# One inference step of a hybrid decoder on one core: in the mix stage the norm factors move from the operands to the results

### What is the reference?

```python
def rms_norm(x, g):
    xf = x.astype(jnp.float32)
    y = xf * lax.rsqrt(jnp.mean(xf * xf, axis=-1, keepdims=True) + RMS_EPS)
    return (y * g.astype(jnp.float32)).astype(x.dtype)
...
    mixed = jnp.concatenate([rms_norm(ssm_y.astype(x.dtype), lw['g_out_ssm']),
                             rms_norm(attn_o.astype(x.dtype), lw['g_out_attn'])], axis=-1) @ lw['w_out']
    h = x + mixed
    h = h + peer_ffn(rms_norm(h, lw['g_ffn']), lw['peer_w_q'], lw['peer_subkeys'], lw['peer_u'], lw['peer_v'])
```

### What does the change do?

Three edits, all around the mix stage. With r the attention's root mean square (epsilon included):

- The first product takes the attention's half times its gain, but not divided by r, and the recurrence's half multiplied by r. The quotient by r is taken on the results: tiles 0 to 7 are multiplied by 1/r as they leave PSUM (`sq[:, n]` holds the product), and then added to `hT`.
- The second product takes `hT` times the gain `g_ffn`, split into new buffers `y_hi` and `y_lo` as each of the tiles 0 to 7 comes out; tiles 8 to 23 are multiplied by the second 1/rms as they leave PSUM, on VectorE in place of ScalarE. The normalised `h` for the experts (`hn`, `x_hi`, `x_lo`) is made beside tiles 9 to 14, the transposes stand behind tile 16 in place of tile 9.
- Squares are added up by VectorE into one block, and TensorE makes one column sum (two matmuls) of it. ScalarE takes the root straight from PSUM with scale and bias; a one-element root at the end of the sample attention brings its table in early. The first weight load stands ahead of the two gain loads; `w_raw` has three buffers in place of four.

The diff, cut to its core:

```diff
@@ sample_attention_stage, the end of ScalarE's stream
+            nc.scalar.activation(wst[:, 2:3], k.ones[:, 0:1], ACT.Sqrt)
@@ new
+def stepped_products(pe, x, u_hi, u_lo, out, steps, made, counts):
+
+    left = [2 * KD + KD] * 2
+    for part, i in steps:
+        pe.wait_ge(made[part], counts[part][i])
+        for h in range(2):
+            for u in ((u_hi, u_lo) if part == HI else (u_hi,)):
+                first, left[h] = left[h] == 3 * KD, left[h] - 1
+                mm = product(pe, out[:, h, 0:HALF], u[:, i], x[part][:, i, HALF * h:HALF * h + HALF], first, left[h] == 0)
+    return mm
@@ mix_stage
+        total, rms, hn = sq[:, 0], sq[:, KD - 1], sq
+        MADE = [4, 5, 6, 7, 0, 1, 2, 3]
+        FIRST_LO = [4, 5, 6, 7, 0, 1, 2, 3]
@@ scalar
+            def root(n, dim):
+                act.wait_ge(summed, n)
+                nc.scalar.activation(halves(rms), sums, ACT.Sqrt, bias=eps[:, 0:1], scale=1.0 / dim).then_inc(rms_ready, 1)
             for c in range(4):
                 nc.scalar.activation(sq[:, c], k.mixT[:, 4 + c], ACT.Square).then_inc(squared, 1)
+            w_high(0)
+            act.wait_ge(ld, 32)
+            attn_high(0)
+            attn_high(1)
+            act.wait_ge(eps_set, 1)
+            root(1, 512)
+            attn_high(2)
+            attn_high(3)
             for c in range(4):
-                x_high(c, k.mixT)
-            w_high(0)
+                act.wait_ge(ssm_ready, c + 1)
+                nc.scalar.activation(as_r(k.x_hi[:, c]), k.mixT[:, c], ACT.Copy).then_inc(x_hi_made, 1)
             w_high(1)
...
             for n in range(OUT):
                 w_high(n + 2)
                 act.wait_ge(h_ready, n + 1)
+                nc.scalar.activation(as_r(y_hi[:, n]), k.hT[:, n], ACT.Copy, scale=gf[:, n:n + 1]).then_inc(y_hi_made, 1)
                 nc.scalar.activation(sq[:, n], k.hT[:, n], ACT.Square).then_inc(squared, 1)
...
@@ vector
+            dve.wait_ge(squared, 1)
+            add_up(0, 4)
             dve.wait_ge(ld, 32)
+            attn_low(0)
+            attn_low(1)
+            dve.wait_ge(rms_ready, 1)
             for c in range(4):
+                V.tensor_tensor(k.mixT[:, c], k.mixT[:, c], rms, ALU.mult).then_inc(ssm_ready, 1)
+            attn_low(2)
+            attn_low(3)
             for c in range(4):
+                dve.wait_ge(x_hi_made, 5 + c)
+                V.tensor_tensor(as_r(k.x_lo[:, c]), k.mixT[:, c], k.x_hi[:, c], ALU.subtract).then_inc(x_lo_made, 1)
+            inverse(1)
             for n in range(OUT):
                 dve.wait_ge(multiplied, n + 1)
+                v(V.tensor_tensor(halves(sq[:, n]), tile(n)[:, :, 0:HALF], halves(rinv[:]), ALU.mult))
+                V.tensor_tensor(k.hT[:, n], k.hT[:, n], sq[:, n], ALU.add).then_inc(h_ready, 1)
+                dve.wait_ge(y_hi_made, n + 1)
+                V.scalar_tensor_tensor(out=as_r(y_lo[:, n]), in0=k.hT[:, n], scalar=gf[:, n:n + 1], in1=y_hi[:, n],
+                                       op0=ALU.mult, op1=ALU.subtract).then_inc(y_lo_made, 1)
+                if n:
+                    dve.wait_ge(squared, 5 + n)
+                    last = V.tensor_tensor(total, total, sq[:, n], ALU.add)
...
+            inverse(2)
+            for n in range(OUT, ALL):
+                dve.wait_ge(multiplied, n + 1)
+                V.tensor_tensor(halves(k.qp[:, n - OUT]), tile(n)[:, :, 0:HALF], halves(rinv[:]), ALU.mult).then_inc(q_copied, 1)
+                if OUT + 1 <= n < OUT + 5:
+                    for c in (2 * (n - OUT - 1), 2 * (n - OUT - 1) + 1):
+                        V.scalar_tensor_tensor(out=hn[:, c], in0=k.hT[:, c], scalar=gf[:, c:c + 1], in1=rinv[:],
+                                               op0=ALU.mult, op1=ALU.mult).then_inc(hn_ready, 1)
...
@@ tensor
+                elif n == OUT:
+                    steps = [(part, c) for part in (HI, LO) for c in range(KD - 1)] + [(HI, KD - 1), (LO, KD - 1)]
+                    stepped_products(pe, (y_hi, y_lo), *w, steps, (y_hi_made, y_lo_made), (in_order, in_order)).then_inc(multiplied, 1)
+                    column_sums(2)
```

More of the change, by code:

```diff
@@ L1711, in _, with load @@
         def _(sp):
+            def load(n):
+                if n >= RAW:
+                    sp.wait_ge(w_lo_made, n - RAW + 1)
+                sp.dma_start(w_raw[:, n % RAW].rearrange("p i n -> p (i n)"), k.d["w_mix"][n]).then_inc(w_ld[n % RAW], 16)
+            load(0)
             for dst, src in ((ga, k.d["g_out_attn"]), (gf, k.d["g_ffn"])):
                 sp.dma_start(dst[:], src).then_inc(ld, 16)
[L1714 to L1718, removed]
+            for n in range(1, ALL):
+                load(n)
             sp.dma_start(k.subkeys[:], k.d["subkeys"]).then_inc(k.keys_ld, 16)
@@ L1773, in _, with add_up @@
             V = nc.vector
-            def mean_square(dim, n):
-                dve.wait_ge(summed, n)
-                for h in range(2):
-                    v.go(V.tensor_scalar(rinv[:, HALF * h:HALF * h + HALF], ps[:, 6 + h, 0:HALF], 1.0 / dim, EPS, ALU.mult, ALU.add))
-                v.wait()
-                V.reciprocal(rinv[:], rinv[:]).then_inc(ms_ready, 1)
-            def x_low(c, src, n):
-                dve.wait_ge(x_hi_made, n + 1)
-                V.tensor_tensor(as_r(k.x_lo[:, c]), src[:, c], k.x_hi[:, c], ALU.subtract).then_inc(x_lo_made, 1)
+            def add_up(first, count):
+                for c in range(1, count):
+                    dve.wait_ge(squared, first + c + 1)
+                    last = V.tensor_tensor(total, total, sq[:, c], ALU.add)
+                    if c < count - 1:
+                        v(last)
+                last.then_inc(added_up, 1)
@@ L1788, in _, with attn_low, inverse @@
+            def attn_low(c):
+                dve.wait_ge(x_hi_made, c + 1)
+                V.scalar_tensor_tensor(out=as_r(k.x_lo[:, 4 + c]), in0=k.mixT[:, 4 + c], scalar=ga[:, c:c + 1], in1=k.x_hi[:, 4 + c],
+                                       op0=ALU.mult, op1=ALU.subtract).then_inc(x_lo_made, 1)
+            def inverse(n):
+                dve.wait_ge(rms_ready, n)
+                v(V.reciprocal(rinv[:], rms))
+            dve.wait_ge(squared, 1)
+            add_up(0, 4)
             dve.wait_ge(ld, 32)
-            mean_square(512, 1)
+            attn_low(0)
@@ L1796, in _ @@
-            for c in range(4, KD):
-                x_low(c, k.mixT, c)
+                dve.wait_ge(x_hi_made, 5 + c)
+                V.tensor_tensor(as_r(k.x_lo[:, c]), k.mixT[:, c], k.x_hi[:, c], ALU.subtract).then_inc(x_lo_made, 1)
+            inverse(1)
             for n in range(OUT):
                 dve.wait_ge(multiplied, n + 1)
-                hs = k.hT[:, n].rearrange("p (h n) -> p h n", h=2)
-                V.tensor_tensor(hs, hs, tile(n)[:, :, 0:HALF], ALU.add).then_inc(h_ready, 1)
@@ L1811, in _, with column_sums @@
         @block.tensor
         def _(pe):
-            def column_sums(n, first):
-                for c in range(n):
-                    pe.wait_ge(squared, first + c + 1)
-                    for h in range(2):
-                        mm = nc.tensor.matmul(ps[:, 6 + h, 0:HALF], k.ones[:], sq[:, c, HALF * h:HALF * h + HALF],
-                                              start=(c == 0), stop=(c == n - 1))
+            def column_sums(n):
+                pe.wait_ge(added_up, n)
+                for h in range(2):
+                    mm = nc.tensor.matmul(ps[:, 6 + h, 0:HALF], k.ones[:], total[:, HALF * h:HALF * h + HALF], start=True, stop=True)
@@ L1819, in column_sums @@
                 mm.then_inc(summed, 1)
-            column_sums(4, 0)
+            in_order = [c + 1 for c in range(KD)]
+            as_made = [MADE.index(c) + 1 for c in range(KD)]
+            as_made_low = [FIRST_LO.index(c) + 1 for c in range(KD)]
+            column_sums(1)
             for n in range(ALL):
-                if n == OUT:
-                    column_sums(KD, 4)
                 pe.wait_ge(w_lo_made, n + 1)
```

87 lines of the change are left out of this document (43 added, 44 removed).

### What does the profiler show before the change?

One profiled execution on the slowest core, in us unless ns is written; L12 is line 12 of the kernel. 1 busy time (PEld: TensorE's weight loads), 2 busy tenths in 40 slices (PEclk: granted clock), 3 DMA queues, 4 the chain that ended last, 5 costly groups with the idle time before them and its releaser, 6 DMA issues. The chain is left out here.

```text
span 2369.2 us, 36619 instructions
## 1 busy us (share of the span) xinstructions
PE 2171.8 (92%) x11589; PEld 1902.8 (80%) x11589; DVE 1612.4 (68%) x3723; ACT 840.5 (35%) x1573; POOL 733.9 (31%) x651
## 2 busy tenths in 40 slices
PE   7986998776789999996999899999999999999989
PEld 5555887543689999996888798888899999999978
DVE  6657122656430178998889787777898989898853
ACT  2130122552322233344887333332332323233231
POOL 0520221203123355452444222222433333333303
PEclk9997799778889999998999899999999999999999
DMA  5216433505312244444666777778888878787711
GB/s 213 25 32 146 129 116 120 163 10 169 103 63 72 89 154 137 137 136 166 196 188 200 268 300 300 296 301 329 294 297 289 301 279 304 282 307 280 269 65 41
DMA packets 194281, 448.24 MB, mean 189 GB/s; under 512 B 26433, under 2 KB 109634, under 8 KB 184642
## 3 DMA queue, kind: packets, MB, share of 16 engines
q1 hardware_dynamic: 137314, 222.02, 28.5%
q0 software_dynamic: 44288, 156.92, 19.2%
q10 hardware_dynamic: 12576, 67.97, 7.4%
HBM read 394.07 MB, written 54.80 MB: 189 GB/s over the span
## 5 line engine op out<-in xcount | busy, mean ns | idle before, releaser
L2750 PE MATMUL e_ps<-w_hi,v_hi 128*128 128x448 f32 x512 | 190.7, 372 | 11.9 <-DVE w_lo L2618 7.1
L1646 PE MATMUL e_ps<-x_hi,u_hi 128*128 128x448 f32 x512 | 187.9, 367 | 5.6 <-DVE u_lo L2548 5.6
L2439 ACT ACTIVATE v_hi<-v_raw 128x512 fp32r<-128x512 f32 x256 | 158.4, 624 | 96.3 <-PE e_ps L2762 46.4
L2762 PE MATMUL e_ps<-w_hi,v_hi 128*128 128x448 f32 x512 | 187.7, 367 | 4.1 <-issue 4.1
L2750 PE MATMUL e_ps<-w_lo,v_hi 128*128 128x448 f32 x512 | 189.1, 369 | 0.0
L2750 PE MATMUL e_ps<-w_hi,v_lo 128*128 128x448 f32 x512 | 189.1, 369 | 0.0
L1646 PE MATMUL e_ps<-x_lo,u_hi 128*128 128x448 f32 x512 | 187.7, 367 | 0.0
L1646 PE MATMUL e_ps<-x_hi,u_lo 128*128 128x448 f32 x512 | 187.7, 367 | 0.0
L2762 PE MATMUL e_ps<-w_lo,v_hi 128*128 128x448 f32 x512 | 187.5, 366 | 0.0
L2762 PE MATMUL e_ps<-w_hi,v_lo 128*128 128x448 f32 x512 | 187.4, 366 | 0.0
L1956 POOL TENSOR_TENSOR r_u_lo<-r_u_raw,r_u_hi 128x1024 fp32r<-128x1024 f32 x50 | 134.0, 2681 | 143.4 <-ACT r_u_hi L1908 143.4
(11 more groups left out here) (559 smaller groups left out, 5626.0 us busy)
## 6 DMA issues: line engine op xcount, KB each, us to landing
v_raw<-in_v_tab ACTq DMA_DIRECT2D x62, 1024.0 KB, 7.4
u_raw<-in_u_tab SPq DMA_DIRECT2D x64, 512.0 KB, 5.5
mixT<-gate_scr SPq DMA_DIRECT2D x32, 896.0 KB, 5.9
gate_scr<-gate_stage SPq DMA_DIRECT2D x13, 2048.0 KB, 9.3
r_u_raw<-in_u_tab SPq DMA_DIRECT2D x50, 512.0 KB, 3.8
gelu_scr<-mixT SPq DMA_DIRECT2D x32, 448.0 KB, 2.7
acts_and_rows<-gelu_scr SPq DMA_DIRECT2D x16, 896.0 KB, 8.2
m_w_raw<-in_w_mix SPq DMA_DIRECT2D x24, 512.0 KB, 3.5
```

Of the source, the lines that this page charges most:

```text
L1646: mm = pe.matmul(out, as_r(u), as_r(x[:, i, 0:TD]), start=(i == 0 and n == 0), stop=(i == KD - 1 and n == 2))
L2439: nc.scalar.activation(as_r(v_hi[:, c % 4]), v_raw[:, c // 4, c % 4], ACT.Copy).then_inc(v_hi_made, 1)
L2750: mm = nc.tensor.matmul(ps[:, c, 0:TD], as_r(v[:, c % 4, e]), as_r(w[b][:, e]), start=(first and e == 0 and n == 0), stop=(last and e == E ...
L2762: mm = nc.tensor.matmul(ps[:, 4 + c % 4, 0:TD], as_r(v[:, c % 4, e]), as_r(w[b][:, e]), start=(e == 0 and n == 0), stop=(e == EG - 1 and n ...
```

### How long did it take before?

| | |
|---|---|
| runs, us | 2367.16, 2372.47, 2380.61 |
| median, us | 2372.47 |
| span of the profiled execution, us | 2369.2 |
| the profiled execution's own time | not given apart from its span |
| busy share of the span: PE, DVE, ACT, POOL | 92%, 68%, 35%, 31% |
| mean granted TensorE clock | 0.947 of full |
| the mix stage within the span, us | from about 618.8 to about 812 |

### Did it help?

The edit saved 1.1% of the run time.

The changed kernel took 2346.97 us (median of 4 runs, 2345.82 to 2349.25), the kernel before beside it 2369.97 us (4 runs, 2367.16 to 2380.61): a ratio of 0.989, with a 95% interval from 0.986 to 0.992. The forecast was 2348.4, with a range from 2338 to 2360. The profiled execution took 2347.28 us, 1.7 us more than its span.

A forecast was written before the change was run, and what follows sets the result against it. TensorE's products set the time in most of the mix stage, except around two joins where it idled or ran at a low clock. Terms -3.7 - 21.3 + 0.1 + 0.8 = -24.1 us gave 2348.4 us, range 2338 to 2360.

The forecast's parts named there:

- Second join: Mix stage, tile 7's last product to tile 9's start: 7.36 us where it took 28.67, gain 21.3 us.
- Output tiles: Mix tiles 0 to 7: VectorE, POOL and ScalarE work ends within the 6.37 us pitch; cost 0, cover 1.0 us.
- Rival (2): Tiles 0 to 7: POOL waits behind three VectorE operations, each tile 1.3 us longer, 2359 us; chance 0.11 together with (4).
- Query tiles: Mix stage: added norms, low parts and transposes fit, POOL at worst ending at 6.0 us, under 6.37; cost 0.
- Rivals (3): After the broken tile 0, tiles stay at the low clock, 11.5 us each; ten give 2400 us; chance 0.03.
- (4): The reciprocal only moves the stall to tile 11, if over 7 us later than worked out; chance 0.11 together with Rival (2).
- Early root: End of the stage before mix: preloading the root's table there costs +0.6 us, ends 0 and +0.6.
- First join: Start of the mix stage: tile 0 ends at 637.7 instead of 641.42, gain 3.7 us.
- the clock: Tile 1 could run at the lower clock after about 2 us of TensorE waits in pieces: +0.8 us, 0 to 1.9.
- second turn: Mix start: POOL's low part follows VectorE's first recurrence low part, holding until 634.6; the other three end at 636.6.
- first turn: Mix start: POOL's low part holds VectorE's first attention low part until 626.1; it is done at 626.8.
- rival (1): Mix start: POOL and VectorE take no turns, 3.0 us more gained, 2345 us; chance 0.08.

The follow-up runs named there:

- the early second weight: Changed kernel with weight tile 1's high part ahead of the recurrence's four high parts, so that POOL asks earlier; 2356.96 us, one run.
- the three edits: Changed kernel without early root, weight tile 0's low part on VectorE, tile 1's products with the weight's low part last; 2352.75 us, ratio 0.9926.

### Why was the prediction right, and where it was not?

*Second join, -21.3 us*: -21.5. Tile 9 came 7.19 us after tile 7 where 7.36 was worked out; root and reciprocal were through 12.1 us after tile 7 (687.83 + 3.75; 12.0 forecast), and no tile waited for them. Two experiments split it: the factor on results does most, adding up the squares 6.8 us.

*Output tiles, 0*: in tile 1, E is 641.41. POOL's low part ends at E + 3.8 (4.0 forecast), VectorE's low part at E + 4.4 (4.7), the sum of squares at E + 5.1 (5.4); from tile 1's first product to tile 7's last are 44.59 us against 44.48. Rival (2) would have needed E + 7.7. *Query tiles, 0*: 96.00 of 96 us busy. Rivals (3) and (4) left no trace.

*Early root, +0.6*: +0.61. The load takes 1.28 us and the one-element root starts 0.01 us behind it (614.20, 615.49). The Trainium skill, "ScalarE: Activation LUTs", section "What ACT_TABLE_LOAD costs", would have added a drain of about 1.38 us; by that the term would be near 2.0, and the trace does not agree. Without the early root the join is 0.4 us shorter.

*First join, -3.7, and +0.8 for the clock*: together -2.9 forecast, -4.5 measured (25.32 to 20.84). **The failed step is the second turn.** The prediction let POOL, which would ask while VectorE was in the first of the four recurrence low parts, in behind that one, and had the other three end last, with TensorE waiting for them; that put tile 0's end some 18 us after the first square. In the trace POOL did ask there (630.06) but came in behind all four. The low parts were through early, tile 0 ended about 16.2 us after the first square, and the wait moved to POOL's low part, at 17.3. The first turn, POOL ahead of VectorE's first low part, came as forecast, so rival (1) did not hold either. What happened here is rival (2)'s mechanism, POOL let in only behind a run of VectorE operations, at a place where that rival did not look; in the output tiles it did not happen. The Trainium skill, "SBUF — State Buffer", section "Who interferes with whom", says of VectorE's two-port modes that whoever issues first has the shared ports for the whole instruction. If that holds for two SBUF inputs too, the products by the root with the early second weight agree with it (4.94 us); POOL's 4.63 us behind four low parts, three of which started after it had asked, do not.

*The clock, +0.8 (0 to 1.9)*: 0. The wait that was left was 1.15 us, and the products behind it are 0.13 us apart. The term's cheap end was the true one, but the 2 us of waits in pieces that it was made for never came, so it was not tested. What the prediction missed is the length of the lower level in tile 0: it counted 13 products at 0.24 us, there were 24. It read the 0.43 us of a sum record as the lower level; that is a mean. In the kernel before, the records are 0.48 us apart until 625.00 and 0.24 from 625.37 on, and tile 0's first products ran 0.13 apart; from the kernel before:

```profile
627.27 0.30 PE L1680 MATMUL m_ps<-x_hi,m_w_lo 128*128 128x288 f32 x1
627.40 0.29 PE L1680 MATMUL m_ps<-x_hi,m_w_hi 128*128 128x288 f32 x1
```

With 4 records in place of 16 the rise of the clock moved into tile 0.

*Not in the sum*: 1.9 us that the retrieval's first transfer lost. It takes back the 1.6 us that the first join brought beyond the forecast, and the stretches ahead of and behind the change moved by -2.0 and +2.3 us. So -23.6 us of span, and -23.0 between the medians measured side by side, stand close to the -24.1 of the sum partly by luck: the misses cancel.

### What carries over to other kernels?

A factor that is common to a column of a product's result belongs on the result: it takes the whole chain of sum, root, reciprocal, multiply and split off the path, and leaves its inputs to be made as each tile comes out. Where POOL and VectorE split operands side by side, write the consumer so that it asks last for the operand that can be shut out; that was worth 1.3 to 1.5 us here and cost nothing. A table load can be cheaper in a gap of its own engine than ahead of a barrier that everyone waits for (0.4 us in one run here), as long as nobody waits for what stands behind it: with the three edits the same load was on the path.

### What did the runs show that was not expected?

POOL's low part at the first join took 4.53 to 4.66 us in nine executions of seven kernels, shut out by a chain of VectorE operations without gaps, while in the query tiles of the changed kernel it got in after one (2.50 us beside a VectorE pair of 3.63); neither the waits between them nor the kind of operation explains both.

Less work on TensorE ahead of a join can leave it at the lower clock level behind it: with 16 sum records tile 0's products ran 0.13 us apart from the start, with 4 the first 24 ran 0.24 apart. And with three edits tile 0 started 1.1 us sooner after the first square, but the clock rose no sooner (13.3 us after it, 12.9 in the change).

The retrieval's first 512 KB landed 3.5 us after its issue in both profiles of the kernel before and 5.3 and 5.7 us in both of the change, with nothing in that stage altered; each time it landed late a packet of 16 KB of the instruction queue had started beside it.
